# Seven expert buffers in place of four, an interleaved opening, a summed tile per norm, and a changed order of experts, in a six-layer model on one core

## What was changed

It has five parts.

1. **Buffers.** All 21 slots of a pass rotate through `BUFFERS = 7`: the five of before, `H` and `T` laid side by side (`HT`), and `U` with the space of `wsbs` behind it (`UW`). The first five transfers go out at once; the sixth waits until the plan is made and the first tokens are gathered. The squares for the last norm move from `U` to `B` (`squared`).
2. **Units and order.** The sixth expert by size gets two units in place of three (`MORE` has a new entry for it, should it have more than 64 tokens). The passes are no longer in order of size: `TURN = [0, 6, 1, 2, 5, 3, 4, 7]`, with units 4, 2, 3, 3, 2, 3, 3 and a loop pass of 2. In total 22 units in place of 23, in the same number of passes.
3. **Opening.** Only the columns that are needed first are loaded first (112 KB of the vectors, 320 KB of the constants). A transfer of `w_ada` holds shift tile k and scale tile k of the same channels, and behind them follow strips of the first four slabs of `w_gm_in` for those channels. TensorE works channel tile by channel tile on four banks, eight matmuls each. Slab 4 goes to the idle `C`. The squares of `x` are split between VectorE and ScalarE and added to two tiles.
4. **Modulation tiles in the first gMLP.** POOL's queue starts when slab 3 is done. Of the 32 late tiles 8 are summed ahead of the statistics, 4 behind them, 8 in the loop over `q`, and 12 between the residual additions of `gm_out`.
5. **Norms.** The eighth tile of squares is added to `S` too, so that `summed` reads one tile, and `two_norms` two.

```diff
-RANK_UNITS = [4, 3, 3, 3, 3, 3, 2]
+RANK_UNITS = [4, 2, 3, 3, 2, 3, 3]
+TURN = [0, 6, 1, 2, 5, 3, 4, 7]
...
+BUFFERS = 7
...
+FIRST_PARTS = [(0, 2), (2, 4), (4, 6), (6, 7), (7, 8)]
...
+                   flat_a[:, KE * P:KE * P + SLOT], HT[:, :, :].rearrange("p a t -> p (a t)"), UW[:, 0:SLOT]]
...
+            sp.dma_start(vec[:, 0:VEC_FIRST], ins["vectors"][:, 0:VEC_FIRST]).then_inc(vec_ready, 16)
+            sp.dma_start(con[:, 0:CONST_FIRST], ins["constants"][:, 0:CONST_FIRST]).then_inc(con_ready, 16)
...
+                lo, hi = FIRST_PARTS[parts]
+                if hi == k + 1:
+                    sp.dma_start(ring[:, :, lo * 256:hi * 256],
+                                 ins["w_gm_in"][0:RING, :, lo * 256:hi * 256].rearrange("s p c -> p s c"))\
+                      .then_inc(w_first[parts], 16)
+                    parts += 1
...
-                    for b in range(RING):
-                        sp.dma_start(ring[:, b, 0:tiles * P], src[use * n + b]).then_inc(w_ready[b], 16)
+                    sp.dma_start(flat_c, src[RING]).then_inc(w_ready[0], 16)
+                    for b in range(1, RING):
+                        sp.wait_ge(slab_done, b + 1)
+                        sp.dma_start(ring[:, b, 0:tiles * P], src[RING + b]).then_inc(w_ready[b], 16)
...
                 for n in range(SLOTS):
-                    if n == SLOTS - 1:
-                        b, need = 4, r * SLOTS
-                    else:
-                        b, need = n % 4, r * SLOTS + (n - 3 if n >= 4 else n - 4)
+                    b, need = n % BUFFERS, r * SLOTS + (n - BUFFERS + 1)
                     if not isinstance(need, int) or need > 0:
                         sp.wait_ge(moe_used, need)
+                    if isinstance(r, int) and r == 0 and n == BUFFERS - 2:
+                        sp.wait_ge(plan_ready, 2)
+                        sp.wait_ge(side_done, 1)
...
-            pool.wait_ge(ada_used, ADA_FIRST // 2)
+            pool.wait_ge(slab_done, RING)
...
-                token_sums(0, [S[:, 0, :], T[:, 7, :]], lambda n: sq_ready.wait(pe), bank).then_inc(stat_done.sem, 1)
+                token_sums(0, [S[:, 0, :]], lambda n: sq_ready.wait(pe), bank).then_inc(stat_done.sem, 1)
...
-                    pair_as_made(ps[0], g0 % RING).then_inc(slab_done, 1)
...
+                    for k in range(KD):
...
+                        h_ready.wait(pe)
+                        for b in range(RING):
+                            w = ring[:, b, k * 256:(k + 1) * 256]
+                            for t in range(2):
+                                a, v = (H[:, k, t * P:(t + 1) * P], w) if b else (w[:, t * P:(t + 1) * P], H[:, k, :])
+                                last = mm(ps[b][:, t * TOK:(t + 1) * TOK], a, v, start=(k + t == 0),
+                                          stop=(k == KD - 1 and t == 1))
...
-                square(7, 1).then_inc(sq_ready.tick(), 1)
+                step(square(7, 1))
+                gather_squares(7, 1).then_inc(sq_ready.tick(), 1)
...
+                for k in range(KD):
+                    dve.wait_ge(ada_first[k], 16)
+                    for q in range(2):
+                        ada_tile(B[:, 8 * k + 4 * q:8 * k + 4 * q + 4, :].rearrange("p a t -> p (a t)"), q * KD + k)\
+                            .then_inc(ada_used, 1)
...
+                    tt(T[:, k, :], X[:, k, :], ps[6][:, TOK:512], ALU.mult).then_inc(dve_act.tick(), 1)
...
+                    if i == 0 and m < 3:
+                        for n in range(ADA_FIRST + 20 + 4 * m, ADA_FIRST + 24 + 4 * m):
+                            ada_next(n)
```

More of the change, by code:

```diff
@@ L206, in build @@
         con_ready = sem("con_ready")
+        vec_rest = sem("vec_rest")
+        con_rest = sem("con_rest")
+        w_first = [sem(f"w_first{n}") for n in range(len(FIRST_PARTS))]
         in_ready = sem("in_ready")
@@ L1260, in norm @@
                     .then_inc(root_done.tick(), 1)
-                if shift is not None:
+                if (kind, i) == ("gmlp", 0):
+                    dve_act.wait(act)
+                    for k in range(KD):
+                        act.wait_ge(ada_used, 2 * k + 2)
+                        af(mod[:, k:k + 1], mod[:, k:k + 1], ACT.Identity, bias=V("ada_b", k))
+                        step(af(acol[:, k:k + 1], mod[:, KD + k:KD + k + 1], ACT.Identity, bias=gcol[:, k:k + 1],
+                                scale=V("mix_g", k)))
+                        dve_act.wait(act)
+                        af(H[:, k, :], T[:, k, :], ACT.Identity, bias=mod[:, k:k + 1], scale=acol[:, k:k + 1])\
+                            .then_inc(h_ready.sem, 1)
+                elif shift is not None:
                     for k in range(KD):
@@ L2366, in put @@
                     return ins
-                put(place, 0, units(0), slice(0, 1)).then_inc(put_done, 1)
+                put(place, 0, units(0), slice(TURN[0], TURN[0] + 1)).then_inc(put_done, 1)
                 act_done.wait(dve)
@@ L2591, in lay_out @@
     s, t = np.arange(P)[:, None], np.arange(P)[None, :]
-    blocks = [(s // (2 * L) == t // (2 * L)) & (s // L % 2 == 0) & (t // L % 2 == 1) for L in LEVELS[1:]]
-    blocks += [s == t, s == t, s <= t, np.where(t <= s, 0.0, NEG), np.ones((P, TOK))]
+    blocks = [s == t, np.ones((P, TOK)), np.full((P, P), 1.0 / D), s <= t]
+    blocks += [(s // (2 * L) == t // (2 * L)) & (s // L % 2 == 0) & (t // L % 2 == 1) for L in LEVELS[1:]]
+    blocks += [s == t, np.where(t <= s, 0.0, NEG)]
     blocks += [np.broadcast_to(s == e, (P, P)) for e in range(8)]
```

149 lines of the change are left out of this document (87 added, 62 removed).

## The computation

```python
# first block: 4 layers, conditioned on a vector c
c_act = silu(c)
for i in range(4):
    sh1, sc1, g1, sh2, sc2, g2 = split(c_act @ ada_w[i] + ada_b[i], 6)   # "modulation", 6*1024 values
    h = rmsnorm(x, mix_norm_g[i]) * (1 + sc1) + sh1
    y = [gmlp, mla, hgrn2, gmlp][i](h)                                   # layer 0: gMLP, w_in 1024 -> 4096
    x = x + (1 + g1) * y
    h = rmsnorm(x, ffn_norm_g[i]) * (1 + sc2) + sh2
    x = x + (1 + g2) * conv_ffn(h)                                       # 1024 -> 5632 -> 1024
x = rmsnorm(x, final_g)
# second block: 2 layers
for i in range(2):
    x = x + hybrid_mixer(rmsnorm(x, norm_mix[i]))
    h = rmsnorm(x, norm_ffn[i])
    x = x + (swiglu(h) if i == 0 else moe(h))
return rmsnorm(x, norm_final)

def moe(h):      # 8 experts, each token goes to its top 2; gates are a softmax over those two
    for e in range(8): y[tokens of e] += gate * (silu(h @ w_gate[e]) * (h @ w_up[e])) @ w_down[e]   # 1024 -> 3584 -> 1024
```

## Where the time went without the edit

| what | value |
|---|---|
| median of 3 runs | 3034.24 us (3033.87 to 3035.52) |
| the profiled execution's own time | 3034.34 us |
| its span in the trace | 3032.2 us, 49067 instructions |
| TensorE busy (matmuls) | 2942.1 us, 97% |
| VectorE, ScalarE, GpSimd busy | 1011.3, 435.6 and 92.8 us |
| read from memory | 745.63 MB, 246 GB/s over the span |
| TensorE on the chain of work that ended last | 91% of the span |
| DMA on that chain | 5% |

### Profiler output for the unedited kernel

How to read it: one execution, slowest core, us unless ns; L and a number is a source line. 1 busy time by engine, 2 the same in 40 slices (tenths; PEclk the granted TensorE clock), 3 DMA queues, 4 the chain that set the end, 5 groups by cost and what they waited for, 6 DMA issues and landing times.

```text
span 3032.2 us, 49067 instructions
## 1 busy us (share of the span) xinstructions
PE 2942.1 (97%) x21290; PEld 2206.8 (73%) x21290; DVE 1011.3 (33%) x2308; ACT 435.6 (14%) x895; POOL 92.8 (3%) x180
## 2 busy tenths in 40 slices
PE   5999999999999999999999999999999999999877
PEld 4888888888898888888888888885445345344334
DVE  5526634663364652223227300363100100100101
ACT  1102204220232211102202000121011000100100
POOL 1111000210001100000000000000000000000000
PEclk9999999999999999999999999999999999999999
DMA  9749653874426855444443444436789999999997
GB/s 377 272 159 366 235 169 112 346 281 144 158 84 264 323 178 179 139 144 152 140 162 125 139 152 137 156 111 253 289 332 393 363 384 387 366 385 384 425 427 295
DMA packets 96684, 749.50 MB, mean 247 GB/s; under 512 B 10609, under 2 KB 10993, under 8 KB 46577
## 3 DMA queue, kind: packets, MB, share of 16 engines
q1 hardware_dynamic: 71152, 654.43, 57.0%
q0 software_dynamic: 25344, 92.29, 8.4%
HBM read 745.63 MB, written 1.05 MB: 246 GB/s over the span
## 4 chain that ended last, share of the span: by engine, by line
PE 91%; DMA 5%; DVE 3%; SPq 1%; issue 0%; ACT 0%; DVEq 0%
PE ps L514 27%; PE ps L1155 17%; PE ps L591 16%; PE ps L1181 8%; PE ps L691 4%; PE ps L922 3%; PE ps L544 2%; PE ps L1047 2%; PE ps L610 2%; DMA B<-w_moe_up 2%; PE ps L845 2%; PE ps L524 2%; DMA B<-w_moe_down 2%; PE ps L1126 1%; PE ps L1094 1%; PE ps L865 1%
## 5 line engine op out<-in xcount | busy, mean ns | idle before, releaser
L514 PE MATMUL ps<-H,ring 128*128 128x256 f32 x3840 | 831.4, 379 | 0.0
L514 PEld LDWEIGHTS ps<-H,ring 128*128 128x128 f32 x3840 | 729.7, 190 | 98.9 <-issue 1.0
L591 PE MATMUL ps<-A,ring 128*128 128x256 f32 x2272 | 491.5, 379 | 0.0
L591 PEld LDWEIGHTS ps<-A,ring 128*128 128x128 f32 x2272 | 432.1, 190 | 58.3
L1155 PE MATMUL ps<-ring,B 128*32 128x512 f32 (+1 forms) x3680 | 323.4, 507 | 12.4 <-DMA ring<-w_moe_up 12.2
L1155 PEld LDWEIGHTS ps<-ring,B 128*32 128x32 f32 x3680 | 118.8, 110 | 212.0 <-issue 156.4
L1155 PE MATMUL ps<-B 128*32 128x512 f32 x2208 | 242.5, 593 | 7.5 <-DMA B<-w_moe_up 7.5
L1920 DVE SCALAR_TENSOR_TENSOR C<-ps,vec,C 128x255 f32<-128x255 f32 (+1 forms) x336 | 146.6, 478 | 202.2 <-ACT C L1324 199.2
L2419 DVE TENSOR_TENSOR C<-C,ps 128x256 f32<-128x256 f32 (+1 forms) x92 | 35.7, 388 | 476.5 <-ACT C L1600 476.5
L1155 PEld LDWEIGHTS ps<-B 128*32 128x32 f32 x2208 | 69.8, 110 | 170.1 <-issue 155.9
L1810 DVE SCALAR_TENSOR_TENSOR B<-B,cact 128x1024 f32<-128x1024 f32 x160 | 188.8, 1220 | 8.7 <-DMA B<-w_ada 8.5
(11 more groups left out here) (401 smaller groups left out, 2226.0 us busy)
## 6 DMA issues: line engine op xcount, KB each, us to landing
ring<-w_moe_up SPq DMA_DIRECT2D x64, 2048.0 KB, 10.5
B<-w_moe_up SPq DMA_DIRECT2D x48, 2048.0 KB, 10.4
ring<-w_ff_up SPq DMA_DIRECT2D x88, 1024.0 KB, 8.1
B<-w_ada POOLq DMA_DIRECT2D x144, 512.0 KB, 8.8
B<-w_moe_down SPq DMA_DIRECT2D x32, 2048.0 KB, 9.9
ring<-w_ff_down SPq DMA_DIRECT2D x64, 704.0 KB, 4.1
ring<-w_gm_in SPq DMA_DIRECT2D x32, 1024.0 KB, 5.4
ring<-w_moe_down SPq DMA_DIRECT2D x16, 2048.0 KB, 9.9
```

Of the source, the lines that this page charges most:

```text
L514: last = mm(bank[:, j * n:(j + 1) * n], ring[:, slot, k * 256 + j * P:k * 256 + j * P + P], src[:, k, :], start=(k == 0), stop=(k == KD - 1))
L591: last = mm(bank, ring[:, g % RING, k * P:(k + 1) * P], src[:, kk, :], start=(kk == 0), stop=(kk == kt - 1))
```

## A guess before measuring

TensorE was taken to bound the longer expert passes, the DMA the last two. Experts 73.9, opening 24.8 and norms 4.8 us sum to 103.5 off 3034.34, giving 2930.8 us; range 2922 to 2952, own forecast 2923 to 2945 (chance 0.69).

## Measured

New time over old: 0.969, so faster.

| | before | changed |
|---|---|---|
| median | 3034.09 us (3033.87 to 3035.52, 4 runs) | 2940.22 us (2939.19 to 2941.44, 4 runs) |
| ratio | | 0.969, 95% interval 0.9673 to 0.9707 |
| the profiled execution, and its span | 3034.34 and 3032.2 us | 2939.19 and 2937.2 us |

A forecast was written before the change was run, and what follows sets the result against it.

The forecast's parts named there:

- The waits of the experts: Experts' two short fixed passes and loop pass: TensorE waits 3 us for DMA in all, bounds 0 and 6.
- Does the lead suffice?: Two-unit expert passes: with seven buffers slot 20 lands at 75.9 us, TensorE reaches it at 76.8; waits 0 to 1.5 us.
- From there one each 4.89: Two-unit expert passes: after slot 6 lands at 7.4 us, every further slot lands 4.89 us behind the last.
- up to 3: Experts' loop pass: TensorE comes to slot 20 at 73 us, the slot lands at 74 to 76; up to 3 us of waiting.
- it just suffices: Two-unit expert passes: next pass's first slot lands at 80.8 us against 80.4 for TensorE; 0 to 1.5 us of waiting.
- rival (a): Experts: the DMA doesn't hold 429 GB/s; 2958 us at 403 GB/s, 2947 at 410; chance 0.14.
- What would show it: Signs in the trace after, among them two-unit passes of 80 to 82 us with DMA waits of at most 2 us.
- Full buffers at each short pass: Experts: order 4, 2, 3, 3, 2, 3, 3, 2 puts at least 27.8 us of DMA surplus ahead of each two-unit pass.
- TensorE's own work is the bound by 2.5 us: Opening, first four slabs: TensorE's work ends at 47.6 us, while the loads would allow 45.1.
- (b): Opening: bound by strips or the VectorE, ScalarE, TensorE chain per channel tile; 8 us more, 2939 us; chance 0.12.
- (c): Experts: DMA streaming 800 us without pause loses its rate, kernel slower than before; point 365 GB/s; chance 0.02.
- (d): Experts: the sixth expert has more than 64 tokens, the loop runs twice; about 90 us more, 3021 us; chance 0.03.

## Afterwards

### Why the prediction was right in its mechanism, and 9 us too low

**What bounds what: right.** That three-unit passes are TensorE's and short passes the DMA's, and that neither the buffers nor the units with their order bring much alone, is shown by the two runs that undo one of them (44.0 and 49.5 us back). The price of TensorE's part was 858.0 us in the prediction (861.0 without its 3 us of waiting) and is 859.0 in the run with half transfers: 80.4 for a short pass is 80.48, 116.6 is 116.62, the loop's 76.4 is 76.6, and the bare scattering, taken at 5.5, is 6.1.

**The waits of the experts: mis-sized, 3 us (0 to 6) against 10.4.** This is the step that failed, and it is 7.4 of the 8.4 us by which the experts fell short; TensorE's part is the other 1.0. "Does the lead suffice?" had slot 20 at 75.9 us and the first slot of the next pass at 80.8. They landed at 77.8 and 82.7 in the second pass and at 79.9 and 84.8 in the fifth, so these waited for 2.3 and 4.4 us where 0 to 1.5 had been counted. Three things were left out.

- The latency. 7.39 us was read at the first transfer of the experts; slot 6 takes 8.8 us behind the four-unit pass and 9.7 behind a three-unit pass, 1.4 and 2.3 more. The 9.7 could have been read in the trace before. The 8.8 could not, and its cause is open: it belongs to the same shift of about 1.2 us that the first transfer itself shows.
- Late slots. 4.89 us is the right step, and fourteen of them make 68.5 us; 68.8 were measured in the second pass, but 70.0 in the fifth, with two late slots.
- Requests that are held up. "From there one each 4.89" takes it that SP always has asked in time. Slot 9 is asked for behind the scattering, 14.6 us behind the start, and its latency counts as much as that of slot 6. In the loop pass it is slot 7 that counts: slot 6 goes out ahead of the bare scattering and lands 4.5 us behind the start of the pass, slot 7 is asked for behind it, at 3.8, and takes 8.8 us.

The loop pass waited for 3.5 us where "up to 3" had been: its slot 20 landed 76.3 us after its start (74 to 76 in the prediction), and TensorE comes to it at 72.9 where nothing makes it wait, in the run with half transfers. The prediction called its estimate "it just suffices", and where something just suffices, each error of a microsecond goes whole into the time. The ends 0 and 6 were not taken from other rows of the kind, and didn't hold it. That the time lies in the range all the same is owed in part to luck: the range was widened upwards by half of rival (a), a lower DMA rate, which did not occur. (Half of its 27 us gives 2944; the text names 2945 and 2952.) Three of the signs in "What would show it" were missed: the short passes take 82.7 and 84.9 us and not 80 to 82, they wait for more than 2 us, and the loop pass waits for more than 3. Single slots came more than 5.0 us apart too, though the means were 4.9 and 5.0.

**Full buffers at each short pass: right.** The order puts at least 27.8 us of surplus ahead of each short pass, which is more than the 22.3 that the short pass before had taken. The run with three long passes shows it: two long passes refill the buffers and one doesn't, and its loop pass then loses 4.4 us.

**Opening: right, -24.8 against -25.4.** The start came earlier (16.85, not 17.7), the 128 matmuls take 30.09 us (29.9 by the sum), slab 4 starts at 46.94 (47.6). One part was less sure than stated: the last pair of modulation tiles landed at 39.31, not 37.6, and the last tile of `H` was ready 0.4 us before TensorE used it. "TensorE's own work is the bound by 2.5 us" should have been by 0.4. ScalarE at that place, with 43.33 of TensorE's timeline above:

```profile
42.33 0.60 ACT L1301 ACTIVATE HT<-HT,mod,acol 128x256 f32<-128x256 f32 x1
```

**Modulation tiles in the first gMLP: zero, as predicted.** From 46.94 to 193.94 the chain is TensorE without a gap. Where VectorE had idled for 12.25 us ahead of the first residual addition, six tiles now end at 148.4 and it still idles for 4.18:

```profile
152.54 0.88 DVE L1740 SCALAR_TENSOR_TENSOR X<-ps,gcol,X 128x256 f32<-128x256 f32 x2 [4.18 <-PE ps L615]
```

**Norms: right, -4.8 against -5.8.** A norm gives 0.45 us by the chain (0.79 to 0.34), not 0.40, and the one between the blocks 0.89, not 0.8. VectorE's added addition stays hidden, as in the earlier trace rows: the last part of `U` is made at 514.70 and TensorE's sums start at 516.21.

```profile
514.70 0.35 DVE L1721 TENSOR_SCALAR UW<-X,acol 128x256 f32<-128x256 f32 x1
...
516.21 0.50 PE L651 MATMUL ps<-con,S 128*128 128x1 f32 x4
```

**The rivals.** (a), a lower DMA rate, names a time near the measured one (2947 at 410 GB/s), but not the cause: the rate held 425 to 427 wherever the DMA was the bound. (b), strips or the chain per tile, gives 2939 and is refuted by the opening's own rows. (c), a DMA that loses its rate when it streams without pause, is refuted by 400 us at 426 GB/s in the run with twenty units; the rule of the Trainium skill behind it ("DMA: Bandwidth & Descriptors", section "Where 436 GB/s comes from", loads from memory bound at about 358 GB/s) does not hold here. Another page of the Trainium skill, "HBM Reference", section "Specifications (TRN2)", has the number that this trace agrees with: a core that streams alone measures about 425. (d): the loop ran once.

### What to carry to other kernels

When a stream through a few buffers must cover a short stage, take the latency from transfers issued in the stage ahead of it, at that stage's pace, and not from the first transfer on an idle queue. Look for the request inside the stage that goes out last against its turn, here behind the scattering, and let the latency count from there. Leave something over for single late transfers, which a few evenly spaced ones don't show. Buffers and order are one change: alone they bought 16 and 22 us, together 65.5, since they let the DMA bank in long passes what it spends in short ones. And once the DMA streams at its limit from end to end, work taken off TensorE buys next to nothing (a unit of 36 us was worth 12 and then about 1), so ask which stage each saving stands in.

### What the runs showed of the hardware

- From issue to landing a transfer of 2048 KB on SP's queue took 7.6 us when it was asked for with none under way (changed kernel, 2130 us). With issues 6.9 us apart it took 8.4 to 9.2 us in the changed kernel, with issues 5.2 us apart, at the ends of the fourth and the seventh pass, 9.4 to 11.4.
- The level of this latency differed between kernels, and kept from place to place in one: the experts' first transfer and those issued 6.9 us apart in the four-unit pass took 7.39 and mostly 7.4 to 7.7 us before, 7.89 and 7.9 to 8.4 with the norms of before, 8.64 and 8.4 to 9.2 in the changed kernel (the first one took 8.49 to 8.82 in ten further runs). It isn't the number of transfers queued behind the first, since the run with four buffers queues four as before and has 8.67. The cause stays open; it cost 1.25 us at the first transfer.
- The DMA held 426 GB/s for 400 us on end. A slot of 2048 KB landed each 4.9 us, but for single ones that came 0.5 to 1.6 us late, up to two in a pass, and whose cause wasn't found.
- Matmuls with a stationary operand of 128x32 cost the same with the DMA writing 379 to 406 GB/s and with 190 to 194: 116.6 us for a three-unit pass in each.
